# First matmul tiles of each layer issued slice by slice behind the layer norm, and x loaded separately as bfloat16

### What is the reference?

```python
for layer in range(2):
    x = layer_norm(ALPHA * x + 0.5 * swiglu(x, ffn1_w_in, ffn1_w_out))
    m = retention_mixer(x) if layer == 0 else rglru_mixer(x)   # both start with x @ w_in
    x = layer_norm(ALPHA * x + m)
    x = layer_norm(ALPHA * x + 0.5 * swiglu(x, ffn2_w_in, ffn2_w_out))

def swiglu(x, w_in, w_out):
    g, u = jnp.split(x @ w_in, 2, axis=-1)
    return (jax.nn.silu(g) * u) @ w_out
```

### Which lines change?

A strand's feed-forward, retention and recurrent layers now wait for the first slice of `xb` only. They take two weight tiles at once (`getw2`) and four PSUM banks, and issue for each slice one matmul into each bank (`slices`); the rest of the layer follows as before, after `wait_x`. The matmuls of the prompt tokens in those two tiles are only reordered; those of the sample tokens stay in the loop.

x is loaded twice from HBM: as bfloat16 straight into `xb` by GpSimd's DMA (`loadxb`), and as float32 into `xa` by SyncE's. The casts of `xa` to `xb` are gone. At the start the float32 loads and the tables wait until the first feed-forward product is written. For the second token group the bfloat16 x is asked for when the final norm of the first begins. The final norm writes its result in place in `xa`, from where it is stored; before, it went to a region of its own.

```diff
         def init():
-            yield ths[0].xb0[6]
+            yield gate["ev"]
+            ptab_b.r["gate"] = gate["tok"]
+            ctab_b.r["gate"] = gate["tok"]
...
             for i in range(NG * NIT):
-                if i == 1:
-                    yield ths[0].xb0[3]
                 if i == 2:
-                    yield ths[0].xb0[5]
+                    yield from loadxb(ths[0], 0, ths[0].xb, ths[0].xbS)
+                if i == 5:
+                    yield from loadxb(ths[1], 0, ths[1].xb, ths[1].xbS)
                 if i >= RING:
...
+        def loadxb(th, g, exb, exbS):
+
+            ci, c0 = th.ci, th.c0
+            o = xcols(g, ci)
+            for kc in range(KC):
+                yield Dma("pool", xb_t[:, kc, c0:c0 + CN], xT_d[:, kc, o:o + CN], xb_b[ci][kc], True, 192)
+                exb[kc].on = True
+            if th.samp:
+                o = xcols(g, 2)
+                yield Dma("pool", xb_t[:, :, PG:T], xT_d[:, :, o:o + SCOL], xb_b[2], True, 96)
+                exbS.on = True
+
         def loadx(th, g, kc, exb, exa):
             ci, c0 = th.ci, th.c0
             xs = xa_t[:, kc, c0:c0 + CN]
             o = xcols(g, ci)
-            if g == 0 and ci == 1:
+            if g == 0:
                 yield gate["ev"]
                 xa_b[ci][kc].r["gate"] = gate["tok"]
             yield Dma("sync", xs, xT_d[:, kc, o:o + CN], xa_b[ci][kc], True, 256)
-            if kc % 2:
-                yield cp("pool", xb_t[:, kc, c0:c0 + CN], xs, (xa_b[ci][kc],), (xb_b[ci][kc],))
-            else:
-                yield act(xb_t[:, kc, c0:c0 + CN], xs, AF.Copy, (xa_b[ci][kc],), (xb_b[ci][kc],))
-            exb[kc].on = True
             yield ts("dve", xs, xs, ALPHA, None, MUL, None, (xa_b[ci][kc],), (xa_b[ci][kc],))
             exa[kc].on = True
...
             yield Dma("sync", xs, xT_d[:, :, o:o + SCOL], xa_b[2], True, 128)
-            yield act(xb_t[:, :, PG:T], xs, AF.Copy, (xa_b[2],), (xb_b[2],))
-            exb.on = True
             yield ts("dve", xs, xs, ALPHA, None, MUL, None, (xa_b[2],), (xa_b[2],))
...
-            yt, yb = y
-            yield act(yt[:, kc, :], yt[:, kc, :], AF.Identity, (yb[kc], ptab_b), (yb[kc],), bias=lb, scale=lg)
+            yield act(z, z, AF.Identity, (zb, ptab_b), (zb,), bias=lb, scale=lg)
             o = xcols(g, ci)
-            yield Dma("sync", yT_d[:, kc, o:o + CN], yt[:, kc, :], yb[kc], False, 256, True)
+            yield Dma("sync", yT_d[:, kc, o:o + CN], z, zb, False, 256, True)
             if g + 1 < NG:
                 yield from loadx(th, g + 1, kc, exb, exa)
 
...
-            y = None
-            if final:
-                r = regs[ci]
-                r.reset()
-                y = (r.alloc([KC, CN], F32), [r.buf(f"y{ci}_{k}") for k in range(KC)])
-                if th.samp:
-                    th.yS = (r.alloc([KC, SCOL], F32), r.buf("yS"))
             left = [KC]
 
             def apply(kc):
                 yield tt("dve", zs[kc], zs[kc], vv, MUL, (zb[kc], fb), (zb[kc],))
-                if final:
-                    yield tt("dve", y[0][:, kc, :], zs[kc], S, ADD, (zb[kc], fb), (y[1][kc],))
-                else:
-                    yield tt("dve", zs[kc], zs[kc], S, ADD, (zb[kc], fb), (zb[kc],))
+                yield tt("dve", zs[kc], zs[kc], S, ADD, (zb[kc], fb), (zb[kc],))
                 left[0] -= 1
                 if left[0] == 0:
                     FP.put(fp)
-                yield from ln_tail(th, kc, idx, final, g, y, exb, exa)
+                yield from ln_tail(th, kc, idx, final, g, exb, exa)
...
             exbS, exaS = Ev(), Ev()
+            if final and g + 1 < NG:
+                sc.spawn(loadxb(th, g + 1, exb, exbS), -0.5)
             sc.spawn(ln(th, idx, final, g, zc, need, exb, exa), 0)
             if th.samp:
...
+        def getw2(th):
+
+            one = yield from getw(th)
+            i = th.pos + 1
+            if th.ci == 1:
+                yield lambda: ths[0].pos > i
+            yield lambda: loaded[i]
+            return one, (ring_t[i % RING], ring_b[i % RING])
+
+        def slices(th, groups):
+
+            c0, xbb = th.c0, xb_b[th.ci]
+            for kc in range(KC):
+                yield th.xb[kc]
+                for out, ob, lhs, wb in groups:
+                    yield mm(out, ob, [(lhs(kc), xb_t[:, kc, c0:c0 + CN])], [wb, xbb[kc]], start=(kc == 0), stop=(kc == KC - 1))
 
...
-            yield from wait_x(th)
             r = regs[ci]
+            yield th.xb[0]
             r.reset()
             h = r.alloc([FJ, CN], BF16)
             hb = [r.buf(f"h{j}") for j in range(FJ)]
@@ -1110,16 +1117,32 @@
                 hSb = [r.buf(f"hS{j}") for j in range(FJ)]
                 evS = [Ev() for _ in range(FJ)]
                 js = []
+            pair = yield from getw2(th)
+            first = []
+            groups = []
+            for j in range(2):
+                its = []
+                w3 = pair[j][0][:].rearrange("p (k c) -> p k c", k=KC)
+                for a in range(2):
+                    it = yield PS
+                    its.append(it)
+                    groups.append((it[0][:, :], it[1], lambda kc, w3=w3, a=a: w3[:, kc, a * 128:(a + 1) * 128], pair[j][1]))
+                first.append(its)
+            yield from slices(th, groups)
+            for j in range(2):
+                sc.spawn(ffn_evac(th, j, first[j][0], first[j][1], h, hb[j], ev[j]), -1)
+            yield from wait_x(th)
             for j in range(FJ):
                 w, wb = yield from getw(th)
                 w3 = w[:].rearrange("p (k c) -> p k c", k=KC)
                 its = []
-                for a in range(2):
+                for a in range(2 if j > 1 else 0):
                     it = yield PS
                     its.append(it)
                     yield mm(it[0][:, :], it[1], [(w3[:, kc, a * 128:(a + 1) * 128], xb_t[:, kc, c0:c0 + CN]) for kc in range(KC)],
                              [wb] + xb_b[ci])
-                sc.spawn(ffn_evac(th, j, its[0], its[1], h, hb[j], ev[j]), -1)
+                if its:
+                    sc.spawn(ffn_evac(th, j, its[0], its[1], h, hb[j], ev[j]), -1)
...
         def retention(th, idx, g):
             ci, c0 = th.ci, th.c0
-            yield from wait_x(th)
+            yield th.xb[0]
             C = shared["ret"]
...
+                if h == 0:
+                    pair = yield from getw2(th)
+                    groups = []
+                    for a, (w, wb) in zip("qk", pair):
+                        w3 = w[:].rearrange("p (k c) -> p k c", k=KC)
+                        for f in range(2):
+                            it = yield PS
+                            groups.append((it[0][:, :], it[1], lambda kc, w3=w3, f=f: w3[:, kc, f * 128:(f + 1) * 128], wb, it))
+                    yield from slices(th, [q[:4] for q in groups])
+                    for n, a in enumerate("qk"):
+                        sc.spawn(rope(g, C, [groups[2 * n][4], groups[2 * n + 1][4]], CN, c0, R[a + "T"][0], R[a + "T"][1], ev[a]), -1)
+                    yield from wait_x(th)
                 for a in ("q", "k"):
                     w, wb = yield from getw(th)
                     w3 = w[:].rearrange("p (k c) -> p k c", k=KC)
                     its = []
-                    for f in range(2):
+                    for f in range(2 if h else 0):
                         it = yield PS
                         its.append(it)
                         yield mm(it[0][:, :], it[1], [(w3[:, kc, f * 128:(f + 1) * 128], xs[kc]) for kc in range(KC)], [wb] + xb_b[ci])
-                    sc.spawn(rope(g, C, its, CN, c0, R[a + "T"][0], R[a + "T"][1], ev[a]), -1)
+                    if its:
+                        sc.spawn(rope(g, C, its, CN, c0, R[a + "T"][0], R[a + "T"][1], ev[a]), -1)
...
         def rglru(th, idx, g):
             ci, c0 = th.ci, th.c0
-            yield from wait_x(th)
+            yield th.xb[0]
...
+            pair = yield from getw2(th)
+            pre = {}
+            groups = []
+            for k in range(2):
+                for m, F in enumerate(REC_PAIRS[k]):
+                    it = yield PS
+                    pre[F] = it
+                    w3 = pair[k][0][:, m * 1024:(m + 1) * 1024].rearrange("p (k c) -> p k c", k=KC)
+                    groups.append((it[0][:, :], it[1], lambda kc, w3=w3: w3[:, kc, :], pair[k][1]))
+            yield from slices(th, groups)
+            yield from wait_x(th)
             for hf in range(2):
...
-                            it = yield PS
                             w3 = w[:, m * 1024:(m + 1) * 1024].rearrange("p (k c) -> p k c", k=KC)
-                            yield mm(it[0][:, :], it[1], [(w3[:, kc, :], xs[kc]) for kc in range(KC)], [wb] + xb_b[ci])
+                            if kind == "x" and F in pre:
+                                it = pre[F]
+                            else:
+                                it = yield PS
```

(13 more changed lines are left out.)

### What did one profiled run look like?

One profiled execution on the slowest core, in us unless ns is written; L12 is line 12 of the kernel. 1 busy time (PEld: TensorE's weight loads), 2 busy tenths in 40 slices (PEclk: granted clock), 3 DMA queues, 4 the chain that ended last, 5 costly groups with the idle time before them and its releaser, 6 DMA issues.

```text
span 3400.8 us, 54465 instructions; the slowest of 8 cores (3366.9 to 3400.8 us)
## 1 busy us (share of the span) xinstructions
PE 3110.1 (91%) x19104; PEld 1461.1 (43%) x19104; DVE 1450.9 (43%) x2637; ACT 1093.0 (32%) x1848; POOL 705.5 (21%) x916
## 2 busy tenths in 40 slices
PE   7999999899999976899899989998899999859996
PEld 3444344344444432344344444443344444324443
DVE  2117556631151197621321266555313313886113
ACT  2114433431131167311321144444212212663112
POOL 2022322210200234310210232222002002332011
PEclk9999999999999988899999999998999999879998
DMA  7532555434434323134544425554344343222441
GB/s 141 101 69 49 138 143 146 125 57 75 69 62 77 64 47 60 34 69 75 131 93 96 79 60 143 139 146 119 63 75 69 64 70 66 42 50 40 75 75 52
DMA packets 106955, 284.59 MB, mean 84 GB/s; under 512 B 16320, under 2 KB 16960, under 8 KB 106432
## 3 DMA queue, kind: packets, MB, share of 16 engines
q0 software_dynamic: 53280, 191.13, 33.3%
q1 hardware_dynamic: 53408, 89.98, 8.2%
HBM read 427.51 MB, written 44.65 MB: 139 GB/s over the span
## 4 chain that ended last, share of the span: by engine, by line
PE 83%; issue 5%; DVE 5%; ACT 4%; DMA 2%; POOL 0%; DVEq 0%; ACTq 0%; SPq 0%; POOLq 0%
PE ps L720 83%; DVE s_xa L755 2%; ACT s_fp L749 1%; DMA s_xa<-xT 1%; ACT s_xb L749 1%; PE ps L730 1%; ACT s_regA L749 1%; ACT s_regC L749 1%; ACT L749 1%; DMA s_regC<-sret 1%; DVE s_regB L760 0%; ACT s_regB L749 0%; DVE s_fp L1595 0%; DMA ret_s<-s_regC 0%; DVE s_regB L755 0%
## 5 line engine op out<-in xcount | busy, mean ns | idle before, releaser
L720 PE MATMUL ps<-s_xb,s_wb 128*128 128x512 bf16 (+1 forms) x10944 | 1757.9, 318 | 137.7 <-ACT s_xb L749 80.5
L720 PEld LDWEIGHTS ps<-s_xb,s_wb 128*128 128x128 bf16 x10944 | 820.3, 98 | 1055.6 <-issue 268.2
L156 POOL DMA_DIRECT2D s_wb<-wts x370 | 203.6, 551 | 1938.2 <-PE ps L720 1716.9
L749 ACT ACTIVATE s_sa<-ps 128x512 bf16<-128x512 f32 (+2 forms) x376 | 218.6, 582 | 1013.4 <-PE ps L720 1013.2
L720 PE MATMUL ps<-s_regB,s_wb 128*128 128x32 bf16 (+1 forms) x3856 | 500.7, 279 | 9.7 <-ACT s_fp L749 4.6
L720 PE MATMUL ps<-s_regA,s_wb 128*128 128x512 bf16 x1928 | 452.6, 383 | 45.0 <-DVE s_regA L755 38.8
L755 DVE TENSOR_TENSOR s_regB<-ps,s_sa 128x512 bf16<-128x512 f32 (+2 forms) x200 | 131.3, 657 | 555.6 <-PE ps L720 542.5
L720 PEld LDWEIGHTS ps<-s_regB,s_wb 128*128 128x128 bf16 x3856 | 249.9, 97 | 265.4 <-issue 30.1
L749 ACT ACTIVATE s_zq<-s_xa 128x512 bf16<-128x512 f32 x192 | 120.8, 629 | 594.0 <-DVE s_xa L760 479.9
L755 DVE TENSOR_TENSOR s_regA<-ps,s_sa 128x512 bf16<-128x512 f32 x176 | 121.7, 691 | 444.4 <-PE ps L720 430.6
L720 PEld LDWEIGHTS ps<-s_regA,s_wb 128*128 128x128 bf16 x1928 | 179.8, 98 | 250.2 <-issue 63.7
(11 more groups left out here) (115 smaller groups left out, 2067.3 us busy)
## 6 DMA issues: line engine op xcount, KB each, us to landing
s_wb<-wts POOLq DMA_DIRECT2D x354, 512.0 KB, 5.7
s_regC<-sret SPq DMA_DIRECT2D x128, 256.0 KB, 4.2
ret_s<-s_regC SPq DMA_DIRECT2D x128, 256.0 KB, 2.8
s_xa<-xT SPq DMA_DIRECT2D x32, 256.0 KB, 9.2
yT<-s_regA SPq DMA_DIRECT2D x16, 256.0 KB, 4.4
yT<-s_regB SPq DMA_DIRECT2D x16, 256.0 KB, 2.5
s_wb<-wts POOLq DMA_DIRECT2D x8, 416.0 KB, 5.1
s_regC<-rot SPq DMA_DIRECT2D x2, 1056.0 KB, 8.7
```

The source lines that it names most:

```text
L156: self.prog[eng].append(("o", lambda e, o=out, i=in_: e.dma_start(out=o, in_=i), d.h, 16))
L720: ins = e.matmul(out, l, r, start=(start and i == 0), stop=(stop and i == n - 1))
L749: return e.activation(out=out, in_=in_, func=func, **kw)
```

### How long did it take before?

| What | Value |
|---|---|
| Time, median of 3 runs | 3379.06 us (3372.85 to 3383.19) |
| Profiled execution | 3402.35 us, span of its slowest core 3400.8 us |
| TensorE matmuls busy | 3110.1 us, 91% |
| VectorE, ScalarE, GpSimd busy | 43%, 32%, 21% |
| Chain that ended last | TensorE 83%, issue 5%, VectorE 5%, ScalarE 4%, DMA 2% |
| DMA | 84 GB/s mean (packets); HBM read 427.51 MB |

### Did it help?

Change in run time: -2.3%.

The changed kernel takes 3299.4 us (median; 3295.98 to 3300.1) against 3378.43 us (3372.85 to 3383.19) for the kernel before, run with it: 0.9765 of the time, 95% interval 0.9748 to 0.9782, or 79.0 us less. The forecast was 3325 us, 3288 to 3362 us.

What follows compares the result with a forecast made beforehand. TensorE was taken to bound the kernel nearly everywhere, with gains where it stands still between layers: 5 (start) + 16 (between groups) + 38 (other waits) = 59 us, less 5, gives 54 us, or 3325 us, range 3288 to 3362 us.

Steps and rivals of the forecast that it cites:

- the wait between the groups: Between the two token groups TensorE waits 15.97 us for store, load and cast; with bfloat16 x early, 16 us gained.
- Start: At the kernel's start, 32 matmuls run while x lands, about 8 us; with x read twice, 5 us gained.
- take-back: 5 us taken off for four PSUM banks held while slices trickle in, and for reordering in retention and the recurrent layer.
- the other waits: Waits on a normed slice outside the group boundary, 64.5 us; first tiles by slices gain 60 per cent, 38 us.
- the ceiling of 101.8 us: Most the change could gain: 80.5 us waiting for cast or normed slices plus 21.3 us before the first matmul.
- The feared slower end: TensorE held before a slice, four banks gone, slows 24 layer starts by 2 us each: about 3400 us; slower 0.06.

### Why was the prediction right, and where it was not?

**The main cause.** The kernel is 79 us faster because TensorE stands still less where a layer begins: of the 72.8 us gained on core 0, 67.2 are idle time of TensorE (295.6 us before, 228.4 after), 9.4 of them in the tail. The larger part comes from the first tiles issued slice by slice: with them alone the kernel took 3313.32 us, 65 us less. With the separate load of x and the norm in place alone it took 3353.01 us, 25 us less. Together they give less than the sum, mostly because both act on the wait between the token groups.

In what follows a stage is the time from the last norm sum of one layer to that of the next, on core 0; matmuls can cross such an edge, and then a stage loses what its neighbour gains.

**The forecast as a whole.** It said 3325 us, a gain of 54 us, and 3299.4 us came out, inside the range. The mechanism was right: layers that start by slices fill TensorE's waits, and an x that is there early removes the wait between the groups. That the sum came as near as it did is in part luck. Start (13.8 us) and take-back (12.5) came out worse than forecast; the wait between the groups (20.5), the other waits (14.7) and the tail (9.4, not in the sum) better. These figures go by stages; part of the take-back and of the wait between the groups is the same work, counted in one stage instead of another, as told below.

**The start was put down as 5 us gained; it lost 8.8 us.** This is the term with the wrong sign. The first stage took 273.6 us before and 282.4 us after, and 274.1 us when the old loading at the start was put back. The forecast counted on 32 matmuls while x was still landing, and they ran (12.44 to 21.89 us; the first matmuls before began at 21.60). It named the second reading of x, but priced it too low. Traffic in the first 85 us, core 0, before (queue, packets, MB, share of 16 engines):

```profile
q0 software_dynamic: 2013, 7.34, 53.8%
q1 hardware_dynamic: 3632, 4.94, 19.7%
```

And in the changed kernel:

```profile
q0 software_dynamic: 5233, 9.05, 69.9%
q1 hardware_dynamic: 3632, 4.94, 20.7%
```

The queue that brings the weights went from 53.8 to 69.9 per cent of the engines' time, the median weight tile landed 13.0 us after its issue instead of 9.4, and the median bfloat16 slice of x after 17.7 us. The second strand's x came late, and TensorE, started sooner, stopped for it six times (11.2 us in all): in the first 100 us it did 434 matmuls where it had done 464, at a granted clock of 0.97 where it had been 1.00. Against the changed kernel with the old loading, 5.1 us of the loss are idle time and 3.3 us longer busy time for the same number of matmuls. Slices and load make this worse together: the new loading cost 3.5 us where layers began tile by tile. Putting back the old loading also put back the order of the loads, so what the second reading costs by itself was not measured.

**The wait between the groups was put at 16 us; the two stages around it gained 36.5.** The forecast took the one longest wait, 15.97 us (17.1 on core 0). The idle time of the two stages fell by 20.0 us (4.66 + 18.24 us before, 2.80 + 0.07 after). The other 16.5 us are busy time, and most of that is not gained: 39 matmuls and 13.0 us of busy time moved into the recurrent stage ahead. With that stage the three gained about 19 us, 15.6 of them idle, and only 3.5 us of busy time is saved: the matmuls behind the gap no longer run slowly (before, the first nine of them took 4.00 us on core 6, 0.44 each, where others take 0.22). So the forecast's 16 us were near to what the wait was worth.

**The other waits on a normed slice were put at 38 us, 60 per cent of 64.5; the stages that hold them gained 52.7, but not by those waits alone.** The sum is over retention, the plain feed-forward stages and the last feed-forward of the second group; 40.7 us of it are idle time. The waits that the profile puts down to a normed slice fell only from 37.1 to 21.2 us in these stages. The forecast counted the stand behind retention (13.6 of 15 us) among them; the profile puts it down to another instruction of VectorE (13.4 us on `s_xa`), and its counterpart in the second group to ScalarE (11.6 us on `s_regC` in two waits). Both went all the same, so the ceiling of 101.8 us was drawn too low. The forecast's 64.5 us also held 23.1 us in the two recurrent stages, and there nothing was won (23.7 after). Where a feed-forward layer follows another, nothing is left idle: the stage went from 256.68 us with 251.93 busy to 250.07 us, all busy. There the share covered was 100 per cent, not 60. And the gap cost more than itself: the same 1634 matmuls took 1.86 us less, while the granted clock of the stage went from 0.99 to 1.00 (around the gap it had been 0.93 on core 6).

**The take-back was put at 5 us; the first recurrent stage alone grew by 17.5.** Its 217.4 us became 234.9, but 13.0 us of that are the busy time moved in from the layer behind it; its idle time grew by 4.5 us. With the recurrent layer alone started as before, the kernel took 3289.86 us: this stage took 220.3 us, its idle time was 56.1 us instead of 63.9, and the layer behind it took 6.5 us more. So the recurrent layer's own slices cost some 6 to 9 us (6 when each kernel is held against the kernel before measured beside it, 9 by the medians). In the changed kernel TensorE is held there once for 23.4 us on a convolution's carry, and VectorE, which writes it, was busy for 21.6 of them; a wait of 18.6 us on VectorE in the kernel before is gone in exchange. The two strands' norm sums in that layer are 59.6 us apart in the changed kernel (1351.28 and 1410.91 us), 23.6 before and 24.2 with the layer put back: the first strand runs ahead, and it seems that then nothing is left to fill the second's waits. That this drift is what costs the time was not tried by itself, and in the second group the recurrent stage didn't grow (223.6 and 223.2 us).

**The tail was not in the sum; it gave 9.4 us (36.4 to 27.0).** The kernel before waited in the last stage for its own stores. The region that held the norm's output kept its old dependence on the first group's stores, counted on semaphores which the second group's stores raised again, so VectorE waited for stores of other slices, 10.6 us in all (6.1 and 4.5). With nothing changed but semaphores of their own per group, the tail took 24.5 us. The chain of waits of the kernel before shows the pattern: at its end stand seven of the y stores, most of them 4.5 us apart. The Trainium skill, "DMA: Bandwidth & Descriptors", section "Rules for kernel authors", says to dedicate a semaphore to a DMA; here semaphores shared by the stores of both groups cost the tail 11.9 us.

**The feared slower end** (TensorE held before a slice with four banks taken, about 3400 us) did not come. Where a feed-forward layer follows another no idle time is left, so the banks were not short there. Its price was also added up wrong: 24 layer starts at 2 us each on 3379 us make about 3427 us.

### What carries over to other kernels?

When an engine works in order and waits for all slices of a normed tensor, issue its first tiles slice by slice between the other strand's last work; price the gap by its idle time and by the slow matmuls behind it, and look for it under every releaser that the profile names, not only under the slice. Look at each stage by itself, but count the instructions in it: work that crosses an edge looks like a loss on one side and a gain on the other. A stage in which this engine is not the limit can lose what the others win, as the recurrent layer did. Loading an input a second time paid where it could be asked for early: between the groups it was asked for from 1548 us on, and TensorE first used it at 1634 us. At the start TensorE was already waiting for it, and the new loading cost 8 us. And when a wait names a store that writes elsewhere, look at which semaphore is counted.

### What did the runs show of the hardware that was not expected?

Loading x as bfloat16 took no less DMA time than loading it as float32, as far as the traces let it be estimated. In the changed kernel, core 0, the converting queue brings weights alone from 1480 to 1540 us, and as many weights and the second group's bfloat16 x from 1540 to 1600 us (packets, MB written, share of 16 engines):

```profile
q0 software_dynamic: 1160, 4.23, 40.6%
q0 software_dynamic: 4502, 6.38, 72.3%
```

The first is 390 us of engine time, 92 us for each MB written or 46 for each MB of float32 read. The second is 304 us more for 2.15 MB of x: 141 us for each MB written, 71 for each MB read. The queue without conversion moved float32 x and the stores of y around the boundary (1640 to 1760 us, kernel before) at 50 us for each MB:

```profile
q1 hardware_dynamic: 6688, 8.65, 22.5%
```

By these numbers a bfloat16 slice of x (128 KB) takes about 19 us of engine time and a float32 slice (256 KB) about 13: the smaller slice was not the cheaper one. This is an estimate; the packets differ in length too (x in 1 KB rows, weights in 4 KB), and what each of the two costs was not separated.
